# Gated linear attention in one stage: gates, prompt and samples together, with key versions by decay products

**Profiler page.** The page is one execution under the profiler, slowest core; times in us unless marked ns, Lnnn a source line. Parts: engine busy times, 40 slices in busy tenths (PEclk is TensorE's granted clock), DMA queues, the critical chain, the costliest instruction groups (busy, mean ns, idle before and its releaser), DMA issues. The chain is left out here.

```text
span 3877.0 us, 55837 instructions
## 1 busy us (share of the span) xinstructions
PE 3522.7 (91%) x21982; PEld 3222.3 (83%) x21982; DVE 1270.1 (33%) x2474; ACT 781.0 (20%) x1720; POOL 942.0 (24%) x485
## 2 busy tenths in 40 slices
PE   8997878999999689999999999958868999999997
PEld 8996656666666488999999989957766899999996
DVE  6613545556555323000032141144413400003123
ACT  1101333434433202000011020025412200001012
POOL 3541111112111051223223422300004132233231
PEclk9999889989999699999999999976667999999999
DMA  4122333323232730121111111100013011111111
GB/s 128 44 48 78 96 99 85 85 77 91 76 89 69 266 109 22 44 54 43 43 49 45 44 33 49 43 7 1 0 49 103 17 44 45 52 43 44 45 47 50
DMA packets 327090, 238.30 MB, mean 61 GB/s; under 512 B 28457, under 2 KB 322098, under 8 KB 325485
## 3 DMA queue, kind: packets, MB, share of 16 engines
q1 hardware_dynamic: 325684, 229.33, 20.4%
q10 hardware_dynamic: 576, 4.33, 0.3%
q0 software_dynamic: 640, 2.10, 0.1%
HBM read 215.35 MB, written 41.40 MB: 66 GB/s over the span
## 5 line engine op out<-in xcount | busy, mean ns | idle before, releaser
L555 PE MATMUL ps<-X_rounded,c_w_hi 128*128 128x344 f32 x2712 | 872.9, 322 | 9.5 <-issue 7.2
L557 PE MATMUL ps<-X_rounded,c_w_rounded 128*128 128x344 f32 x2712 | 869.8, 321 | 0.0
L556 PE MATMUL ps<-c_xla,c_w_hi 128*128 128x344 f32 x2112 | 675.7, 320 | 0.0
L555 PEld LDWEIGHTS ps<-X_rounded,c_w_hi 128*128 128x128 f32 x2712 | 510.8, 188 | 11.3 <-issue 7.7
L557 PEld LDWEIGHTS ps<-X_rounded,c_w_rounded 128*128 128x128 f32 x2712 | 510.4, 188 | 0.0
L501 POOL CAST c_w_hi<-c_w 128x2048 fp32r<-128x2048 f32 (+2 forms) x101 | 156.5, 1550 | 1324.1 <-DMA c_w<-in_w_ffn_up 761.4
L556 PEld LDWEIGHTS ps<-c_xla,c_w_hi 128*128 128x128 f32 x2112 | 399.3, 189 | 0.4
L503 POOL TENSOR_TENSOR c_w_rounded<-c_w,c_w_hi 128x2048 fp32r<-128x2048 f32 (+2 forms) x101 | 370.5, 3669 | 8.1
L555 PE MATMUL ps<-c_f_hi,c_w_hi 128*128 128x344 f32 x1056 | 340.8, 323 | 15.8 <-DVE c_f_lo L922 15.8
L557 PE MATMUL ps<-c_f_hi,c_w_rounded 128*128 128x344 f32 x1056 | 338.4, 320 | 0.0
L556 PE MATMUL ps<-c_f_lo,c_w_hi 128*128 128x344 f32 x1056 | 336.8, 319 | 0.0
(11 more groups left out here) (482 smaller groups left out, 5775.6 us busy)
## 6 DMA issues: line engine op xcount, KB each, us to landing
X<-in_cache_nsa_kv SPq DMA_DIRECT2D x256, 192.0 KB, 2.4
c_w<-in_w_ffn_gate SPq DMA_DIRECT2D x44, 512.0 KB
c_w<-in_w_ffn_up SPq DMA_DIRECT2D x44, 512.0 KB
c_w<-in_w_ffn_down SPq DMA_DIRECT2D x32, 704.0 KB, 4.6
v_packed<-in_cache_nsa_kv SPq DMA_DIRECT2D x256, 64.0 KB, 2.5
in_even_w<-in_w_in_even SPq DMA_DIRECT2D x52, 256.0 KB, 3.1
c_w<-in_w_in_odd SPq DMA_DIRECT2D x50, 256.0 KB, 3.2
se_vp<-v_packed SPq DMA_DIRECT2D x4, 2048.0 KB, 11.6
```

Of the source, the lines that this page charges most:

```text
L555: pe.matmul(dst, whi, xhi, start=first, stop=False)
L556: pe.matmul(dst, whi, xlo, start=False, stop=False)
L557: return pe.matmul(dst, wlo, xhi, start=False, stop=last)
```

**Starting point.**

| what | value |
|---|---|
| median of 3 runs | 3885.91 us (3876.91 to 3887.32) |
| profiled execution, its own time | 3878.84 us |
| its span | 3877.0 us |
| TensorE busy, share of the span | 3522.7 us, 91% |
| VectorE, ScalarE, GpSimd busy | 1270.1, 781.0, 942.0 us |
| first output weights of layer 1 asked for, landed | 2941.0, 2944.2 us |
| first matmul of layer 1's output projection | 2949.4 us |

**Reference program.**

```python
def odd_mixer(x, w_in, w_g2, b_g2, gn_g, w_out, S0):
    h = (x @ w_in).astype(f32)
    q, k, v, g1, r = split_cols(h, ODD_SIZES)
    log_a = jax.nn.log_sigmoid(g1 @ w_g2.astype(f32) + b_g2.astype(f32)) / GLA_TAU
    o, S_new = gla_chunked(q, k, v, log_a, S0)        # heads split off
    o = rms_norm(o, gn_g) * jax.nn.silu(r)
    return o @ w_out, S_new

# gla_chunked, in a chunk: q = q * 128**-0.5, b = cumsum(log_a)
qt = q * jnp.exp(b)
kt = k * jnp.exp(-b)
att = jnp.where(causal, qt @ kt.T, 0.0)
kdec = k * jnp.exp(b[..., -1:, :] - b)
o = qt @ S + att @ v
S = S * exp(b[last]) + kdec.T @ v
```

**Change tried.** The three phases become one. The residual is summed into the rows of `H1` that the values get later, stored to device memory by a transfer that ScalarE issues during the input projection, and read back at the start of layer 1's chain. Gate's silu and the query scale are computed by ScalarE as the projection's rows come. Gate logits go by three column blocks, interleaved with the first chunk. Within a chunk decays are summed in blocks of 16; keys and queries are scaled once relative to their block, and versions of the keys for later groups of 32 are made by multiplying with decay products. Scores are products into row tiles of 16, 32 or 32 to 96 partitions. GpSimd makes the keys, the state's queries, the sum of squares and the gating. In each chunk's iteration one sample's state is updated and read.

```diff
@@ chain_phase, ScalarE
             if odd:
                 norm(nb)
+                act.wait_ge(x_summed, 1)
+                act.dma_start(r.x_spilled, H1[:, OV:OV + KD, :]).then_inc(x_stored, 16)
+                for m in range(8):
+                    act.wait_ge(evicted_p, max(6, 3 * m + 3))
+                    act.activation(H1[:, OR_ + m, :], H1[:, OR_ + m, :], ACT.Silu)
+                for m in range(OQ, OQ + 4):
+                    act.wait_ge(evicted_p, 3 * m + 3)
+                    act.activation(H1[:, m, :], H1[:, m, :], ACT.Copy, scale=128 ** -0.5)
             else:
@@ chain_phase, VectorE
                     keep(n + 2, H1[:, m, cols(c)], m, c)
+                v.tensor_tensor(H1[:, OV:OV + KD, :], r.Xh[:].bitcast(F32), Xlb[:].bitcast(F32), ALU.add).then_inc(x_summed, 1)
                 for n in range(2, 5):
                     for c in range(NB):
                         keep(3 * n + c, H1[:, n, cols(c)], n % 2, c)
+                v.wait_ge(x_stored, 16)
                 with v.Fori(0, 3) as i:
...
-                v.tensor_tensor(r.X[:], r.Xh[:].bitcast(F32), Xlb[:].bitcast(F32), ALU.add)
@@ gla_gate_phase, gla_prompt_phase, sample_state_phase (all taken out) -> gla_phase
+def gla_phase(nc, r):
...
+        @block.gpsimd
+        def _(pool):
...
+            def keys(n):
+                k = r.H[:, OK:OK + 4, cols(n)]
+                EN = EN2[:, n % 2]
+                pool.wait_ge(decayed, n + 1)
+                if n:
+                    pool.wait_ge(att_ready, n)
+                    pool.wait_ge(kd_turned, n)
+                pool.tensor_tensor(K0[:], half(k, 0), half(EN, 0), ALU.mult).then_inc(k0_ready, 1)
+                pool.tensor_tensor(half(EN, 1), half(k, 1), half(EN, 1), ALU.mult).then_inc(k0_ready, 1)
+                pool.wait_ge(ends_ready, n + 1)
+                pool.wait_ge(k0_ready, 2 * n + 2)
+                pool.tensor_tensor(half(EN, 0), K0[:], wide(end(n, 0), 16), ALU.mult).then_inc(kb_ready, 1)
+                pool.wait_ge(kb_ready, n + 1)
+                pool.tensor_tensor(shifted(1, 4), groups(EN), wide(end(n, 1), 32), ALU.mult).then_inc(ke_ready, 1)
+            def queries(n):
+                pool.wait_ge(qf_ready, n + 1)
+                pool.wait_ge(r_ready, n + 1)
+                if n >= 2:
+                    pool.wait_ge(o_ready, n - 1)
+                pool.tensor_tensor(groups(QB2[:, n % 2]), groups(EB2[:, n % 2]), wide(R2[:, n % 2, :, 0:4], 32),
+                                   ALU.mult).then_inc(qb_ready, 1)
+            def add_squares(c):
+                pool.wait_ge(o_squared, c + 1)
+                if c:
+                    pool.wait_ge(o_summed, c)
+                sq = OS[:].rearrange("p (h e) n -> p h e n", e=2)
+                pool.tensor_tensor(SQ, sq[:, :, 0, :], sq[:, :, 1, :], ALU.add).then_inc(sq_summed, 1)
+            def gate(c):
+                pool.wait_ge(o_scaled, c + 1)
+                out = r.H[:, OR_:OR_ + 8, cols(c)]
+                pool.tensor_tensor(out, OS[:], out, ALU.mult).then_inc(gated, 1)
+            keys(0)
+            queries(0)
+            for c in range(TT - 1):
+                keys(c + 1)
+                queries(c + 1)
+                add_squares(c)
+                gate(c)
+            add_squares(TT - 1)
+            gate(TT - 1)
         @block.scalar
...
+            log_gates(0)
+            decays(0)
+            decays(1)
+            log_gates(1)
+            values(0)
+            keys(0)
+            log_gates(2)
+            act.wait_ge(la_ready, NB)
+            act.activation(dec[:], r.LA[:, :, T:N], ACT.Exp, scale=1 / 16).then_inc(dec_ready, 1)
+            act.wait_ge(tok_turned, 1)
+            act.copy(ktok[32:32 + NS, :], r.ps[32:32 + NS, 2, :])
+            act.copy(VROW.rearrange("p (b n) -> p b n", b=2), r.ps[32:32 + NS, 4:6, :]).then_inc(tok_kept, 1)
+            act.wait_ge(tok_kept, 1)
+            for c in range(TT - 1):
                 squares(c)
+                values(c + 1)
+                chosen(c)
+                if c + 2 < TT:
+                    decays(c + 2)
+                keys(c + 1)
                 norms(c)
...
         @block.tensor
...
+            def scores(n):
+                EB, EN = EB2[:, n % 2], EN2[:, n % 2]
+                if n:
+                    pe.wait_ge(att_kept, n)
+                pe.wait_ge(k0_ready, 2 * n + 2)
+                pe.wait_ge(kb_ready, n + 1)
+                pe.wait_ge(ql_ready, 2 * n + 2)
+                pe.wait_ge(qf_ready, n + 1)
+                for h in H4:
+                    for g in range(4):
+                        pe.matmul(bank(3)[32 * g:32 * g + 16, h, 32 * g:32 * g + 16], K0[:, h, g, :],
+                                  EB[:, h, 32 * g:32 * g + 16], start=True, stop=True)
+                    for g in range(4):
+                        pe.matmul(bank(3)[32 * g:32 * g + 32, h, 32 * g + 16:32 * g + 32], EN[:, h, 32 * g:32 * g + 32],
+                                  QL[:, h, g, :], start=True, stop=True)
+                pe.wait_ge(f4_ready, n + 1)
+                for h in H4:
+                    for g in range(1, 4):
+                        mm = pe.matmul(bank(3)[0:32 * g, h, 32 * g:32 * g + 32], V[:, h, (g - 1) * P:(g - 1) * P + 32 * g],
+                                       EB[:, h, 32 * g:32 * g + 32], start=True, stop=True)
+                mm.then_inc(att_ready, 1)
...
+            for c in range(TT - 1):
+                state(c)
+                outputs(c)
                 turn_values(c + 1)
+                if c:
+                    matvecs(c - 1)
+                scores(c + 1)
                 turn_keys(c + 1)
+                outers(c, 0)
                 sums(c)
+                outers(c, 1)
+            state(TT - 1)
+            outputs(TT - 1)
+            matvecs(NS - 2)
+            outers(NS - 1, 0)
+            sums(TT - 1)
+            outers(NS - 1, 1)
+            matvecs(NS - 1)
...
         @block.vector
...
+            def versions(n):
+                t = T2[:, n % 2]
+                v.wait_ge(ke_ready, n + 1)
+                v.tensor_tensor(shifted(2, 3), shifted(1, 4)[:, :, 0:3], wide(t[:, :, 1:4], 32), ALU.mult).then_inc(f2_ready, 1)
+                v.wait_ge(f2_ready, n + 1)
+                v.tensor_tensor(shifted(3, 2), shifted(2, 3)[:, :, 0:2], wide(t[:, :, 2:4], 32), ALU.mult).then_inc(f3_ready, 1)
+                v.wait_ge(f3_ready, n + 1)
+                v.tensor_tensor(shifted(4, 1), shifted(3, 2)[:, :, 0:1], wide(t[:, :, 3:4], 32), ALU.mult).then_inc(f4_ready, 1)
...
+            for c in range(TT - 1):
+                queries(c + 1)
+                state(c)
+                versions(c + 1)
+                if c + 2 < TT:
+                    scan(c + 2)
+                mask(c + 1)
+                moves(c, 0)
                 output(c)
+                moves(c, 1)
...
@@ build
-        gla_gate_phase(nc, r)
-        gla_prompt_phase(nc, r)
-        sample_state_phase(nc, r, False)
+        gla_phase(nc, r)
...
-                    load_out_odd, False)
+                    load_out_odd, True)
```

More of the change, by code:

```diff
@@ L1935, in _ @@
                 scores_kept(i * 2 + 1, HALF - 1)
[L1938 to L1997, removed]
@@ L2000, in gla_prompt_phase @@
-def gla_prompt_phase(nc, r):
-    H4 = range(HEADS)
+def gla_phase(nc, r):
+    H4 = range(HEADS)
+    x = r.X[:].rearrange("p k n -> p (k n)")
+    spare = r.spare[:].rearrange("p k n -> p (k n)")
+    VK = spare[:, 0:1024].rearrange("p (j n) -> p j n", j=8)
+    KT = spare[:, 1024:1536].rearrange("p (h n) -> p h n", h=4)
+    SQ = spare[:, 1536:2048].rearrange("p (h n) -> p h n", h=4)
+    SR = [x[:, u * 1024:(u + 1) * 1024].rearrange("p (h e) -> p h e", h=4) for u in range(4)]
+    az = [x[:, 2048 + 1024 * u:2048 + 1024 * u + 2 * CW].rearrange("p (m n) -> p m n", m=2) for u in range(2)]
+    VM, VROW = x[32:32 + NS, 4096:5120], x[32:32 + NS, 5120:6144]
+    QNf = x[:, 6144:7168]
+    g2, ktok, OQ_ = x[0:16, 7168:7680], x[0:32 + NS, 7168:7680], x[:, 7680:7680 + GV]
+    QN = QNf.rearrange("p (h s c) -> p h s c", h=4, s=NS)
@@ L2030, in gla_prompt_phase @@
+        s_in = [nc.alloc_semaphore(f"gl_s_in{u}") for u in range(4)]
         block = ctx.enter_context(nc.Block())
@@ L2036, in pair, with cols, gate_cols, split @@
             return r.ps[:, b:b + 2, :].rearrange("p b (h n) -> p (b h) n", h=4)
[L2038 to L2046, removed]
+        def cols(n):
+            return slice(n * P, (n + 1) * P)
+        def gate_cols(c):
+            return slice(c * CW, (c + 1) * CW)
+        def split(tile):
+            return tile.rearrange("p h (g u i) -> p h g u i", u=2, i=16)
@@ new lines, in half, with groups, shifted, wide @@
+        def half(tile, u):
+            return split(tile)[:, :, :, u, :]
+        def groups(tile):
+            return tile.rearrange("p h (g i) -> p h g i", i=32)
+        def shifted(level, n):
+            at = (level - 1) * P
```

(241 more changed lines are left out.)

381 lines of the change are left out of this document (82 added, 299 removed).

**Estimate beforehand.** Dependencies, not one engine, were taken to bound the stage: 50 us until the loop, 7 x 22 = 154, tail 28, together 232 instead of 385; storing and reloading may give back 8. Predicted 3740 us, range 3680 to 3805.

**Outcome.** New time over old: 0.957, so faster.

The kernel after takes 3715.72 us (median of 4 runs, 3708.41 to 3722.03) against 3882.61 before: 0.957 of it, 95% interval 0.9547 to 0.9593, so 167 us less. The forecast of 3740 us, with its range of 3680 to 3805, held; the saving was forecast as 146.

What follows compares the result with a forecast made beforehand.

Steps and rivals of the forecast that it cites:

- the front: Start of the stage after the input projection, until the loop over the chunks: 50 us.
- the place is bound by dependencies: Where the change acts, dependencies bound the kernel, not one engine; VectorE and ScalarE wait for TensorE and each other.
- The stage from the projection's end to the next chain's first weights: Residual sum, gates, prompt and samples: 232 us instead of 385, 153 less.
- seven chunks at 22: Loop over the prompt chunks, each serial through TensorE: 7 x 22 = 154 us.
- the tail: Last term of the stage, added to the 50 us until the loop and the seven chunks: 28 us.
- The 8 us that storing and reloading the residual should give back: Storing the residual and reading it back, 4.2 MB each way, may give back 8 us.
- the weight load sets the price of a score product, and narrow loads halve it: Score products in a chunk: 88 records at 0.1 us, 9 us instead of 12.6.
- The other terms of the chunk: New chunk beside scores 9: outputs 8, turns and sample products 4, norm and scaling 1 beyond overlap; together 22 us.
- GpSimd runs mostly beside this: GpSimd's seven operations in a chunk, about 11 us, run mostly beside the chain through TensorE.
- The strongest way to the other side: Narrow products cost twice wide, GpSimd's in-order queue joins each chunk's chain: chunk over 44 us, near 3,900; slower 0.03.

**Why the prediction was right, and where its sum was off.**

**The measured outcome.** The kernel became 167 us faster, and three steps, each timed, add up to it. Moving the residual sum and the silu under the projection, alone in the old kernel, took it from 3883 to 3862 us: 21. The new gates and the new prompt chunk, with the samples still in a phase of their own, took it on to 3768: 95. Folding the samples into the chunks took it to 3716: 52. The largest part, and so the main cause, is the reworked gate and prompt stage; from the traces of the two kernels around that step its chunks give 71 us (30.2 to 20.1 each, over seven) and the front up to the first chunk's scores 26. In the chunk most of it is the score products: made narrow in the old kernel and nothing else changed, they gave 51 us (a chunk 30.7 to 23.4); made wide again in the new one, they cost 36 (22.1 to 26.8 over the same seven chunks).

**That the place is bound by dependencies, and what the change takes off the path: right.** The prediction held that the engines wait for each other in a chain, so that what leaves the chain comes off the time. In the old chunk the score products lay almost wholly on that chain: made narrow they took 4.4 us instead of 12.2, and the chunk fell by 7.3. The stage from the projection's end to the next chain's first weights went from 385 to 216 us; 232 was predicted. The front (the first gates and the first chunk's scores, until the loop over the chunks) was put at 50 us and took 42 (2564 to 2606 us of the span); seven chunks at 22 were put at 154 and took 146.5; the tail was put at 28 and took 27. Each term was a little large, 16 us together. The 8 us that storing and reloading the residual should give back were some 4 at most, and with that part alone in the old kernel the trace shows none. These two make up 20 of the 21 us by which the saving was larger than the 146 forecast.

**That the weight load sets the price of a score product, and narrow loads halve it: right in direction, too small in size.** Nine microseconds a chunk were predicted for the score products. In TensorE's order through one chunk of the new kernel the 64 small records (16 query columns) take 0.8 us and the 24 with key versions (keys scaled by decay products for later groups of positions) 2.8: 3.6, or 0.04 us a record and not 0.1. The small ones start 0.009 us apart (58 of them between 2659.14 and 2659.65) while each lasts 0.18, so records overlap. The old price that the prediction started from, 0.20 us a record, was in part the clock's: wide records took 0.116 us at a granted clock of 1.00 and 0.214 at 0.50. At one clock narrow products in the old kernel cost a third of that (0.038) and a quarter (0.050). That the width of the weights counts shows in the key versions: with the same 32 query columns, 64 records have a busy time of 8.4, 10.6 and 13.0 us as the weights widen from 32 to 64 to 96 columns. The Trainium skill says in "TensorEngine Tiling (Array Packing)", section "Tiling Modes", that different tiles can load weights and multiply in parallel. The trace is in line with it: the records that go round four output tiles start 0.009 us apart, and those that all write from output partition 0 on start 0.12 apart. But the two kinds also differ in query columns, 16 and 32, and in the keys, and in the small kind the two records of one product, which share a tile, start as close together (0.007 us) as those of different tiles; no run here set these apart.

**The other terms of the chunk were wrong one by one, and it is luck that their sum came out near.** The prediction added outputs 8, scores 9, turns (transposes) and sample products 4, norm and scaling 1: 22 us. Outputs were put at 8 us by doubling the busy time of one of the two kinds of records that alternate there. But such records overlap, and both groups count the overlap: in the order of time the outputs took 4.9 us in the old chunk, and take 3.6 in the new. So outputs and scores were put 9.8 us too high. Against that the state product (3.4) and the sum of squares (2.0) had no term in the sum, and turns (2.0), the samples' outer products (4.0) and their reading (0.5) came to 6.5 instead of 4. With the scores and the wait of 1.8 the pieces of TensorE's order make the 20.7 us.

**That GpSimd runs mostly beside this: right.** Its seven operations were put at about 11 us a chunk and took 8.0. In one chunk of the new kernel its keys were done at 2657.75 us of the span; VectorE took them up at 2659.57, after its update of the prompt's state, and TensorE waited 1.76 us for the last key version. So the only wait of TensorE in a chunk follows there from VectorE's order and not from GpSimd's. Making the key versions ahead of the state update was not tried.

**The strongest way to the other side** was that a narrow product costs twice a wide one and that GpSimd joins the chain of each chunk. Neither happened: a narrow record cost a third to a quarter of a wide one, and in the chunk told above GpSimd's keys lay ready 1.8 us before they were taken up.

**What is left open.** Of the 71 us by which the chunks got shorter in the middle step, 51 were shown alone; that the rest comes from fewer exponentials, from gating on GpSimd and from one product less for the sum of squares was not tried part by part, nor was the 26 us of the front beyond what the traces show.

**What to carry to other kernels.**

Price small matmuls by when they start, one after the other, and not by the busy times of their groups: records that alternate overlap, and narrow products that go round the output tiles cost a tenth of wide ones here (0.012 against 0.116 us a record, both at a granted clock of 1.00). Where two stages stand one after the other and the busiest engine waits in both, put the work of the first into the waits of the second: here 4.5 us of TensorE work per chunk cost 1.3 in the chunk compared, and 2.1 on average. After such a change look for the one wait that is left in the busiest engine's order, and for what the engine that it waits for does just before: it is the next thing to try.

**What the runs showed of the hardware that was not expected.**

With less work TensorE ran more of the chunk at its lower clock. With the samples in a phase of their own the granted clock of a chunk was 0.68 in four of five chunks and 0.77 in one; with a sample in each chunk it was 0.74 to 0.76 in five of six and 0.65 in one. The clock has two levels here, 1.2 and 2.4 GHz, so more of the chunk ran at the lower one. The 24 records behind the wait for the key versions then took 4.0 us at 0.54 instead of 2.8 at 0.94, each from its start to the next operation's. But having no gaps did not keep the clock up either: with the wide score products put back TensorE was busy without a gap, and the granted clock of a chunk was 0.62 to 0.71. What decides the clock no run here shows.

An operation on VectorE can take far longer while GpSimd multiplies. The timeline after shows the copy of the decays at the block ends (128 x 32) once in the first chunk and once beside GpSimd's gating:

```profile
2581.34 0.19 DVE L2385 COPY gl_ends<-gl_eb 128x32 f32<-128x32 f32 x1
...
2651.78 2.35 POOL L2103 TENSOR_TENSOR H<-gl_os,H 128x1024 f32<-128x1024 f32 x1 [12.01 <-DVE gl_os L2430]
2652.40 1.77 DVE L2385 COPY gl_ends<-gl_eb 128x32 f32<-128x32 f32 x1
```

It took 1.77 us instead of 0.19, and ended when the gating did. With the samples in a phase of their own the copy came just before the gating and took 0.17 us; there the next operation, a product of queries and decays (128 x 256), met the gating and took 2.51 us; in the kernel after it comes behind the gating and takes 0.83:

```profile
2652.40 2.35 POOL L2087 TENSOR_TENSOR H<-gl_os,H 128x1024 f32<-128x1024 f32 x1 [11.09 <-DVE gl_os L2371]
2652.52 2.51 DVE L2330 TENSOR_TENSOR gl_ql<-H,gl_eb 128x256 f32<-128x256 f32 x1
```

So the delay belongs to the meeting and not to the copy. The Trainium skill names, in "GPSIMD Engine Reference", section "Key points", contention between the two engines over shared memory interfaces, for VectorE instructions in a 2-port performance mode or with two inputs from there. The times agree with a wait of that kind for the product, which has two such inputs; whether the copy, which has one, runs in such a mode no run here shows. What the delay costs the kernel was not tried.
